# Constant matrices and small parameters from single transfers, clearing stages folded into their neighbours, and another load order in front of one projection

## The diff under test

- The constant matrices of block 1 lie side by side in one DRAM tensor and go to one buffer (`Library`) that lives through block 1: the first two matrices before the input, the other columns in one transfer behind it. Those of blocks 2 and 3 go to a second buffer in one transfer at the start of the output projection of block 1. Matrices of which only 64 columns are used are stored with 64.
- All small parameters come in one transfer into one buffer (`par`), which the stages read in place. The loads and the waits on them are gone from every stage.
- The gate weights, the gate rows and the low-rank matrices of `rwkv_prepare` are also loaded during `entry`; SyncE waits for them in the normalisation behind it, before it issues the store of the hidden state.
- The three `clear` stages are gone; their memsets are done by GpSimd inside `gates`, `pz`, `pb` and `rwkv_prepare`.
- `pb` issues the weights of its first tile, then six pieces of the reload, the weights of its second tile, the other two pieces, and so on; ScalarE rounds a piece of weights and then the two pieces of input that belong to it.
- Two averaging matrices are replaced by ones with a factor: `unit` takes the factor (`share`) as the scale of its logarithm, and `rwkv_finish` multiplies by 64 in its product on VectorE.

```diff
+class Library:
+    def __init__(self, part, name, names):
+        self.names, self.starts, at = names, {}, 0
+        for n in names:
+            self.starts[n] = at
+            at += width_of(n)
+        self.columns = at
+        self.tile = part.sb(name, [P, at])
+
+    def __call__(self, n):
+        return self.tile[:, self.starts[n]:self.starts[n] + width_of(n)]
...
+def parameter(dram, name):
+    at = 0
+    for n, size in PARAMETERS:
+        if n == name:
+            return dram["par"][:, at:at + size]
+        at += size
...
-    def load_matrices(self, eng, where, names, sem):
-        for i, n in enumerate(names):
-            j = NAMES.index(n)
-            eng.dma_start(where[:, i, :], self.dram["matrices"][j * P:(j + 1) * P, :]).then_inc(sem, 16)
-        return 16 * len(names)
...
# project
+                for k in range(j * per, (j + 1) * per if first and reload is not None else 0):
+                    nc.scalar.wait_ge(reloaded[k], 16)
+                    nc.scalar.activation(rounded(reload[1][:, k, :]), reload[1][:, k, :], ACT.Copy).then_inc(refreshed, 1)
...
-            if mode == "conv":
-                for j in range(4):
-                    sp.dma_start(params["taps"][:, j, :], extra["taps"][:, j, :]).then_inc(params_ready, 16)
...
-            if reload is not None:
-                kept, home = reload
-                for k in range(k_tiles):
-                    sp.dma_start(home[:, k, :], kept[:, k, :]).then_inc(reloaded[k], 16)
-
             def load(f, s, i):
                 sp.wait_ge(product_done, f + 1)
                 for j in range(pieces):
                     sp.dma_start(w[s][:, piece(j), :], w_view[:, piece(j), column(f)]).then_inc(w_ready[s][j], 16)
-            if incoming is None:
+            if reload is not None:
+                kept, home = reload
+                for f in range(n_tiles):
+                    for k in {1: range(6), 2: range(6, k_tiles)}.get(f, ()):
+                        sp.dma_start(home[:, k, :], kept[:, k, :]).then_inc(reloaded[k], 16)
+                    load(f, f % 2, 0)
+            elif incoming is None:
                 each_tile(sp, load)
...
+        @block.gpsimd
+        def _(pool):
+            for where in cleared:
+                nc.gpsimd.memset(where, 0.0)
...
# entry
-            part.load_matrices(sp, ident, ["ident"], loaded)
+            sp.dma_start(first.tile[:, 0:2 * P], dram["matrices_first"][:, 0:2 * P]).then_inc(loaded, 16)
             for t in range(1, NT1):
                 sp.dma_start(rows[:, t, :], dram["x"][0, (t - 1) * P:t * P, :]).then_inc(arrived[t], 16)
             sp.wait_ge(cleared, 1)
             sp.dma_start(rows[FRONT:P, 0, :], dram["meta_tokens"][:, :]).then_inc(arrived[0], 16)
+            sp.dma_start(dram["par"][:, :], dram["parameters"][:, :]).then_inc(loaded, 16)
+            early(sp)
+            sp.wait_ge(loaded, 32)
...
# delta_rule; the same in rwkv, mamba, gla and the other stages with matrices
-            part.load_matrices(sp, mt, names, S["loaded"])
             sp.dma_start(keep[0], keep[1]).then_inc(S["kept"], 16)
...
-            pe.wait_ge(S["loaded"], 16 * len(names))
...
# first_block
+            def early(sp):
+                with nc.allow_non_contiguous_dma(reason="24 columns of gates"):
+                    for to, at, n in ((0, 4 * D_A, 6), (6, P_A + P_B + P_C - H_C, 12), (18, 4 * D_A + 6, 6)):
+                        sp.dma_start(w_gates[:, :, to:to + n], w_view[:, :, at:at + n]).then_inc(rest_in, 16)
+                for i, n in enumerate(("gate_bias", "gate_log")):
+                    sp.dma_start(rows_gates[:, i, :], dram[n].to_broadcast([P, H_A + H_C])).then_inc(rest_in, 16)
+                sp.dma_start(first.tile[:, 2 * P:], dram["matrices_first"][:, 2 * P:]).then_inc(rest_in, 16)
+                sp.dma_start(lora[0:64, :], dram["rw_w2"][:, :]).then_inc(rest_in, 16)
+                sp.dma_start(lora[64:128, :], dram["rw_a2"][:, :]).then_inc(rest_in, 16)
+                sp.dma_start(w0[:, :], dram["rw_w0"][:, :]).then_inc(rest_in, 16)
...
-            clear(nc, dram, "c1", pool[:, :, :S1], hn[:, :, :S1])
-            gates(nc, dram, hn, decay, beta, dt)
+            gates(nc, dram, hn, decay, beta, dt, w_gates, rows_gates, (pool[:, :, :S1], hn[:, :, :S1]))
...
-            clear(nc, dram, "c3", pool[:, :, :S1])
-            project(nc, dram, "pb", hn, S1, w, P_A, KD, 17, C1, W1, pool, S1, 0, "shift", {"mu": dram["rw_mu"]}, spare=pool[:, 18:22],
-                    reload=(kept[:, :, S1:], hn_hi[:, :, S1:]), **split)
+            project(nc, dram, "pb", hn, S1, w, P_A, KD, 17, C1, W1, pool, S1, 0, "shift", {"mu": parameter(dram, "rw_mu")}, spare=pool[:, 18:22],
+                    reload=(kept[:, :, S1:], hn_hi[:, :, S1:]), cleared=(pool[:, 0:17, :S1],), **split)
...
# first_out
-                beside=[(dram["fixed"][:, i, :], matrix_of(dram, n)) for i, n in enumerate(("ones", "ident"))])
+                beside=[(dram["fixed"].tile[:, :], dram["matrices_later"][:, :])])
```

More of the change, by code:

```diff
@@ L58, in constant_matrices @@
         "after": r > c,
-        "from": r >= c,
         "neg_before": -1.0 * (r < c),
@@ L65, in constant_matrices @@
         "head_mean": (r // 64 == c // 64) / 64.0,
[L66 to L70, removed]
     }
@@ L80, in constant_matrices @@
     m["gla_shift"], m["gla_keep"] = shift, keep
+    near = lambda a: np.where(r < 64, a[:, :64], a[:, 64:])
+    join = []
     for l in range(LEVELS):
         b = 2 ** l
[L83 to L88, removed]
+        join.append(1.0 * ((r // (2 * b) == c // (2 * b)) & (r // b % 2 == 1) & (c // b % 2 == 0) | (r == c)))
+    for l in range(1, LEVELS - 1):
+        m[f"near{l}"] = near(join[l])
+    m["turned0"], m["ident64"] = near(join[0].T), near(1.0 * m["ident"])
     g = lambda tile, i: (tile * P + i) // 192
@@ L93, in constant_matrices, with pair, width_of @@
                 m[f"group{a}{b}"] = (g(a, r) == g(b, c)) / 192.0
-    return {k: np.broadcast_to(v, (P, P)).astype(np.float32) for k, v in m.items()}
-NAMES = list(constant_matrices())
+    return {k: np.broadcast_to(v, (P, v.shape[1])).astype(np.float32) for k, v in m.items()}
+FIRST_MATRICES = ["ident", "ones", "neg_ident", "upto_mid", "before_mid", "before", "upto", "after", "neg_before", "head_mean",
+                  "group00", "group01", "group10", "group11", "group12", "group21", "group22",
+                  "turned0", "ident64"] + [f"near{l}" for l in range(1, LEVELS - 1)]
+LATER_MATRICES = ["ones", "ident", "head_mean", "neg_from", "neg_ones", "before", "zeros", "gla_shift", "gla_keep"]
+PARAMETERS = (("norm_pre", 8), ("real", 1), ("dn_conv", 72), ("dn_norm", 6), ("mb_conv", 56), ("mb_conv_b", 14), ("mb_D", 6), ("mb_norm", 6),
+              ("rw_mu", 17), ("rw_a0", 4), ("rw_k_k", 4), ("rw_k_a", 4), ("rw_r_k", 4), ("rw_ln_w", 4), ("rw_ln_b", 4),
+              ("norm_post", 8), ("g_mix_2", 8), ("conv_w_2", 12), ("g_out_2", 8), ("g_mlp_2", 8), ("g_ple_2", 8), ("g_final_2", 8),
+              ("norm_mix_g_3", 8), ("sgu_norm_g_3", 4), ("gla_half", 2), ("gla_norm_g_3", 4), ("norm_mlp_g_3", 8))
+N_PARAMETERS = sum(n for _, n in PARAMETERS)
+class Library:
[8 more added lines that the diff above has]
+        return self.tile[:, self.starts[n]:self.starts[n] + width_of(n)]
+    def pair(self, n):
+        at = self.starts[n]
+        return self.tile[:, at:at + 2 * P].rearrange("p (a c) -> p a c", a=2)
+def width_of(n):
+    return 64 if n in ("turned0", "ident64") or n.startswith("near") else P
+def parameter(dram, name):
[4 more added lines that the diff above has]
+        at += size
 class Part:
@@ L249, in project @@
         if norm is not None and not split_already:
-            gains, gains_in = part.sb("gains", [P, k_tiles]), part.sem("gains_in")
+            gains = norm["gain"]
             if norm["sums"] is not None:
@@ L434, in _ @@
             finish = None
[L435 to L438, removed]
             if mode in ("conv", "shift"):
@@ L592, in _, with normalise @@
             finish_tiles(dve, split_weights, finish)
-def normalise(nc, dram, name, src, src0, gain, chunks, width, dst, add=False, scratch=None, beside=None):
+def normalise(nc, dram, name, src, src0, gain, chunks, width, dst, add=False, scratch=None, beside=None, awaited=None):
     with Part(nc, name, dram) as part:
-        mats = part.sb("mats", [P, 1, P])
-        gains = part.sb("gains", [P, KD])
+        ones, gains = dram["first"]("ones"), gain
         buffers = part.sb("square", [P, 2, KD, width]) if scratch is None else None
@@ L611, in _ @@
         def _(sp):
-            part.load_matrices(sp, mats, ["ones"], loaded)
-            sp.dma_start(gains[:, :], gain).then_inc(loaded, 16)
+            if awaited is not None:
+                sp.wait_ge(*awaited)
             if beside is not None:
@@ L646, in _ @@
                 for k in range(KD):
-                    mm = nc.tensor.matmul(total[:, c % 2, :width], mats[:, 0, :], square[c % 2][:, k, :],
```

(131 more changed lines are left out.)

229 lines of the change are left out of this document (77 added, 152 removed).

## The computation

```python
# block 1: three mixers over 16 meta tokens + 1024 tokens
hn = rms_norm(h, norm_pre)
p_a, p_b, p_c = split(hn @ w_in)
mixed = concatenate([gated_deltanet_group(p_a, dn_conv, ...),   # chunked delta rule, 6 heads of 128
                     rwkv7_group(p_b, rw_mu, ...),              # token shift, then a recurrence, 8 heads of 64
                     mamba2_group(p_c, mb_conv, ...)])          # chunked state space, 12 heads of 64
h = h + rms_norm(mixed @ w_out, norm_post)
# block 2: gated convolution and stick-breaking attention, feed-forward, gated embedding
# block 3: gated linear attention and spatial gating, feed-forward, final norm
```

## Baseline

| what | value |
|---|---|
| device time, median of 3 runs | 5021.25 us (5016.74 to 5024.23) |
| span of the profiled execution | 5014.0 us |
| TensorE matmuls busy | 4462.6 us (89%) |
| VectorE busy | 1957.0 us (39%) |
| ScalarE busy | 1544.5 us (31%) |
| GpSimd busy | 461.0 us (9%) |
| DMA, share of 16 engines | 15.2% (222.90 MB) |

### Profiler output for the unedited kernel

How to read it: one execution, slowest core, us unless ns; L and a number is a source line. 1 busy time by engine, 2 the same in 40 slices (tenths; PEclk the granted TensorE clock), 3 DMA queues, 4 the chain that set the end, 5 groups by cost and what they waited for, 6 DMA issues and landing times. The chain is left out here.

```text
span 5014.0 us, 73871 instructions
## 1 busy us (share of the span) xinstructions
PE 4462.6 (89%) x29107; PEld 3611.7 (72%) x29107; DVE 1957.0 (39%) x2928; ACT 1544.5 (31%) x2758; POOL 461.0 (9%) x368
## 2 busy tenths in 40 slices
PE   6968988977796996989999899999989968999998
PEld 5957887955793885857733678888767766788887
DVE  4534424334223555233244343333443164433433
ACT  3442224323223333221177332222332133321221
POOL 0014300022000110002033100000110001000001
PEclk8989999988896998989999999999999989999999
DMA  2110012111211002211100111111101121111112
GB/s 89 45 55 2 2 27 64 42 53 46 79 36 33 9 9 97 58 55 38 42 28 10 34 51 46 51 47 50 50 27 51 38 68 41 43 49 48 49 49 69
DMA packets 353465, 222.90 MB, mean 44 GB/s; under 512 B 27938, under 2 KB 334402, under 8 KB 353236
## 3 DMA queue, kind: packets, MB, share of 16 engines
q1 hardware_dynamic: 353236, 219.64, 15.2%
HBM read 174.69 MB, written 24.02 MB: 40 GB/s over the span
## 5 line engine op out<-in xcount | busy, mean ns | idle before, releaser
L2679 PE MATMUL ffp_acc<-ff_m_hi_rounded,ffp_w_hi_rounded 128*128 128x512 f32 x1024 | 399.8, 390 | 3.8 <-DVE ff_m_rounded L2749 3.8
L2679 PE MATMUL ffp_acc<-ff_m_hi_rounded,ffp_w_rounded 128*128 128x512 f32 x1024 | 399.4, 390 | 0.0
L2679 PE MATMUL ffp_acc<-ff_m_rounded,ffp_w_hi_rounded 128*128 128x512 f32 x1024 | 399.3, 390 | 0.0
L2679 PE MATMUL ffp_acc<-ff_inner_hi_rounded,ffp_w_hi_rounded 128*128 128x512 f32 x1024 | 398.3, 389 | 0.0
L2679 PE MATMUL ffp_acc<-ff_inner_hi_rounded,ffp_w_rounded 128*128 128x512 f32 x1024 | 398.3, 389 | 0.0
L2679 PE MATMUL ffp_acc<-ff_inner_rounded,ffp_w_hi_rounded 128*128 128x512 f32 x1024 | 398.3, 389 | 0.0
L2690 ACT ACTIVATE ffp_w_hi_rounded<-ffp_w 128x256 fp32r<-128x256 f32 x512 | 189.5, 409 | 442.1 <-DMA ffp_w<-w_mlp_dram 216.6
L2745 DVE TENSOR_TENSOR ffp_w_rounded<-ffp_w,ffp_w_hi_rounded 128x256 fp32r<-128x256 f32 x512 | 217.1, 463 | 132.0 <-ACT ffp_w_hi_rounded L2690 124.0
L2679 PEld LDWEIGHTS ffp_acc<-ff_m_hi_rounded,ffp_w_hi_rounded 128*128 128x128 f32 x1024 | 192.9, 188 | 47.2 <-issue 6.8
L2679 PEld LDWEIGHTS ffp_acc<-ff_m_rounded,ffp_w_hi_rounded 128*128 128x128 f32 x1024 | 192.8, 188 | 40.2
L2679 PEld LDWEIGHTS ffp_acc<-ff_m_hi_rounded,ffp_w_rounded 128*128 128x128 f32 x1024 | 192.9, 188 | 39.9
(11 more groups left out here) (599 smaller groups left out, 10297.7 us busy)
## 6 DMA issues: line engine op xcount, KB each, us to landing
ffp_w<-w_mlp_dram SPq DMA_DIRECT2D x256, 128.0 KB, 2.2
ffp_w<-w_up_dram SPq DMA_DIRECT2D x128, 128.0 KB, 2.1
ffp_w<-w_down_dram SPq DMA_DIRECT2D x128, 128.0 KB, 2.2
pa_w<-w_in_dram SPq DMA_DIRECT2D x72, 128.0 KB, 2.5
pb_w<-w_in_dram SPq DMA_DIRECT2D x68, 128.0 KB, 2.5
p1o_w<-w_out_dram SPq DMA_DIRECT2D x32, 256.0 KB, 4.1
b1o_mix<-mix SPq DMA_DIRECT2D x16, 512.0 KB, 11.9
mamba_stage<-b_pool SPq DMA_DIRECT2D x9, 896.0 KB, 5.5
```

The source lines that it names most:

```text
L2679: mm = nc.tensor.matmul(acc[s][:, c, :], rounded(a[:, s, k, :]), rounded(b[:, k, at]), start=(k == 0 and i == 0), stop=(k == KD - 1 and i ...
```

## Timing with the edit

The kernel now needs 1.2% less time.

| | before | changed |
|---|---|---|
| device time, median | 5020.66 us (5016.74 to 5024.23, 4 runs) | 4951.93 us (4943.99 to 4961.16, 4 runs) |
| ratio to before | | 0.9876, 95% interval 0.9862 to 0.9890 |
| span of the profiled execution | 5014.0 us | 4954.6 us |
| TensorE matmuls busy | 4462.6 us | 4454.3 us |
| mean granted clock, share of 2.4 GHz | 0.936 | 0.942 |

The ratio stands for 62 us (0.0124 x 5020.66), the two medians are 69 us apart, and the spans 59 us. TensorE does the same 29107 matmuls in nearly the same busy time. What went is idle time at the starts of stages.

What follows compares the result with a forecast made beforehand. It took most of the program to be bound by TensorE, unchanged, with gains only at stage starts waiting on SyncE's late transfers. Savings of 59 us less 2 of costs gave 57 us, or 4964 us, between 4946 and 4984.

Steps and rivals of the forecast that it cites:

- Gates: Start of gates: first matmul could come where the clearing stage began, 46.3 instead of 56.36, saving 10 us.
- Delta rule, mamba, RWKV recurrence: Starts of these stages: without their matrix loads, 7.5, 6.5 and 5.9 us less, landing time included.
- The `pb` projection: Start of pb: weights first, first reloaded piece rounded about when before, TensorE following piece by piece, 11 us less.
- Taps of the `pd` projection: Start of pd: tap loads go but the 3.2 MB store ahead stays, so only 1 of 6 us saved.
- Smaller starts: Savings at rwkv_prepare 4.8 us, rwkv_finish 2.8, gla 2.7, taps of pa 2.1, second clearing stage 1.7.
- The seven single gains: Seven smaller stage starts, each about 0.45 us less, 3 us in all.
- What stood against it: Costs: larger transfer ahead of the output projection's weights, about 1.5 us, and some delay in entry, 0.5 us.
- the strongest way to a slower end: Early transfers delay the hidden-state store, normalisation ends 20 us later, starts bound otherwise: about 5032 us; chance of slower 0.02.

## Afterwards

### Why the prediction was right

**The cause.** The kernel became 62 us faster (ratio 0.9876), and the main cause is that stages no longer start with their own loads of matrices and small operands. With just the loads of the gates, the delta rule, mamba, the low-rank step of RWKV and the RWKV recurrence put back at the stage starts, TensorE stood idle 33.6 us longer there, and the kernel took 4988.5 us, or 0.9934 of the time before: half of the gain was gone. Waiting with the reload until behind the first weights in the `pb` projection is worth 6.8 us, and folding the three clearing stages 6.2 us; both were put back alone and read at the stage starts. The operands at the end of RWKV (3.7 us), the taps of the first projection (1.6 us) and the matrices of the gated linear attention (2.6 us) are read from the traces, and were not undone. The forecast was 4964 us, by a sum of such starts worth 57 us; the changed kernel took 4951.9 us (median).

**Gates: forecast 10 us, measured 10.3.** Of it 6.2 us are the loads and 3.1 us the clearing stage, by undoing each alone; the last 1 us was not told apart. The step that the first matmul would come where the clearing stage began was right: 46.24 us, where the memset began at 46.09 before.

**Delta rule, mamba, RWKV recurrence: forecast 7.5, 6.5 and 5.9 us, measured 8.0, 7.4 and 5.9.** The issue time of 6.04, 5.11 and 5.85 us in the trace before was the larger part. The timeline of before shows the rest for the first two, where GpSimd makes the first product and waits for what SyncE issued last, in mamba two small operands behind the matrices:

```profile
353.92 0.82 POOL L1281 TENSOR_TENSOR delta_dec<-delta_mats,b_decay 128x384 f32<-128x384 f32 x1 [305.05 <-DMA delta_mats<-matrices_dram]
...
1038.27 0.43 SPq L1893 DMA_DIRECT2D mamba_par<-mb_D_dram  x1
1038.74 0.43 SPq L1894 DMA_DIRECT2D mamba_par<-mb_norm_dram  x1
```

In the delta rule the last matrix was there 353.92 - (346.20 + 6.04) = 1.7 us after the end of the issues. In mamba the two small operands took another 0.43 us of SyncE each, and GpSimd began its product, released by the second, at 1040.46 us, 1.3 us after the end of its issue. In the RWKV recurrence the next load landed as late after its own issue as before (2.7 and 2.8 us), so only the issue time was won. Packing alone would not have done it: with the same number of bytes in one transfer at the start of each of these stages, 13.1 us of 22.1 us stayed lost, since 0.85 MB took 5.96 us from issue to use. The Trainium skill, "DMA: Bandwidth & Descriptors", section "Anatomy of one DMA — SWDGE (gpsimd) path", gives about 2.0 us plus the bytes at 436 GB/s for transfers issued by GpSimd; the estimate by it for 0.85 MB is 3.95 us. These transfers were issued by SyncE, with other transfers right behind them, and took longer, so here the measured 5.96 us decides.

**The `pb` projection: forecast 11 us, measured 9.4.** The mechanism was right: with the weights issued ahead of the reloaded input, TensorE now follows the reload piece by piece. The mis-sized term is when the first piece is ready. The forecast took it to be rounded as early as before, 6.4 to 7.5 us after the start of the clearing stage, and its 11 us put the first matmul at 6.6 us, where the rounding has hardly begun. The rounding started 7.0 us after the start of the stage, since four pieces of weights are issued ahead of the piece (1.92 us of SyncE), and TensorE began another 1.2 us later, when ScalarE had rounded it: at 8.2 us. So 0.6 us of what was missing is the later arrival, and the other microsecond is the rounding, which the sum left out. Putting the reload back ahead of the weights alone cost 6.8 of the 9.4 us.

**Taps of the `pd` projection: forecast 1 of 6 us, measured nothing.** Five small loads stood between the store of the mixer's output and the first weights. They are gone, and the weights arrive as late as before. The timeline of before at this place, and then that of the changed kernel:

```profile
774.38 0.37 SPq L358 DMA_DIRECT2D mix<-b_pool  x1
774.80 4.26 SPq L361 DMA_DIRECT2D pd_taps<-mb_conv_dram  x4
779.10 1.24 SPq L363 DMA_DIRECT2D pd_bias<-mb_conv_b_dram  x1
780.70 5.31 SPq L377 DMA_DIRECT2D pd_w<-w_in_dram  x8
785.54 1.33 ACT L329 ACTIVATE pd_w_hi_rounded<-pd_w 128x256 fp32r<-128x256 f32 x4 [14.45 <-DMA pd_w<-w_in_dram]
```

```profile
758.62 0.37 SPq L385 DMA_DIRECT2D mix<-b_pool  x1
759.34 9.97 SPq L389 DMA_DIRECT2D pd_w<-w_in_dram  x8
770.37 1.72 ACT L355 ACTIVATE pd_w_hi_rounded<-pd_w 128x256 fp32r<-128x256 f32 x4 [15.12 <-DMA pd_w<-w_in_dram]
```

ScalarE gets the first weights 785.54 - 774.38 = 11.2 us after the issue of the store, and 770.37 - 758.62 = 11.7 us now, though their issue began 6.3 us after it before and 0.7 us now. What sets the time is the store of 3.2 MB ahead of them: it landed 9.6 us after its issue before and 11.0 us now, and in the changed kernel the 16 DMA engines were busy without a break from 761 to 771 us. The Trainium skill, "DMA: Bandwidth & Descriptors", section "Queues, rings and completion order", states that all transfers issued by SyncE share one ring on each of the DMA engines, whose descriptors are consumed in ring order; the two traces agree.

**Smaller starts: forecast 4.8 us for the low-rank step, 2.8 for the end of RWKV, 2.7 for the gated linear attention, 2.1 for the taps of the first projection and 1.7 for the second clearing stage; measured 4.9, 3.7, 2.6, 1.6 and 1.2.** For the end of RWKV the timelines of before and of the changed kernel show it in the idle time of TensorE ahead of its first matmul:

```profile
1931.66 2.71 PE L1770 MATMUL rwend_ps<-b_pool,rwend_mats 128*128 128x352 f32 x4 [5.21 <-DMA rwend_par<-rw_ln_b_dram]
```

```profile
1882.34 2.10 PE L1731 MATMUL rwend_ps<-b_pool,b_first 128*128 128x352 f32 x3 [1.53 <-PEq L151]
```

The seven single gains, forecast at 3 us, show in no start by more than 0.7 us (ahead of the gated embedding, 3.4 to 2.7 us); where the stage waits for weights or for a row sum anyhow, they were hidden.

**What stood against it: forecast 1.5 us ahead of the output projection, measured 1.8, and 0.5 us in the first stage, where nothing was left of it.** TensorE waits 25.0 instead of 23.2 us ahead of the output projection. About 1.0 us of it lies behind the larger transfer of matrices (11.8 instead of 10.8 us from its issue to the first matmul), and 0.8 us in the end of the stage ahead, whose cause is not shown. The store of the hidden state, which the forecast named as the strongest way to a slower end (a normalisation that ends some 20 us later), was held up: it was issued at 23.67 instead of 19.66 us. The normalisation began 1.0 us later and ended as early as before (its last matmul at 39.9 against 39.8 us), since the store is not what it waits for last.

**What the sum leaves over.** The starts add up to about 53 us less idle time, and the stages themselves to about 6 us less, as the sum over all differences between the two profiled executions (59 us). These 6 us can't be put down to the change: single stages went either way (`pb` 5.2 us and `mamba` 2.8 us shorter, `pd` 4.0 us and the delta rule 1.9 us longer), and in the four kernels with one part undone, with the same code in most of these stages, they came out otherwise again. Nor is the change ruled out as a cause. `mamba` took 188.6 us before, at a mean granted clock of 0.82 (a mix of its two levels, 0.50 and 1.00 of 2.4 GHz), and 181.1 to 186.0 us at 0.84 to 0.87 in all five kernels with the change, so a part of the gain may come by way of the clock; each of these kernels has one profile. So the forecast of 57 us came nearer to the 62 us than its terms deserve: the starts gave 4 us less than the sum, and what made up for it, like the spread of the changed kernel's runs over 17 us, is not explained by the starts.

### What to carry to other kernels

A stage that begins with its own loads pays for each issue (here 0.47 us) and then for the landing of the last one (1.3 to 2 us), in full, if the engine that bounds it needs the data first; load constants while another stage computes, and count what is at the start of a stage, not the bytes. Packing alone recovers the issue time but not the landing: here at most 9 of 22 us. And before counting a removed load as a gain, look at what stands ahead of its neighbours in the queue: behind a 3 MB store it was worth nothing.

### What the runs showed of the hardware

A long stream of the same matmuls ran at one of two paces, at a granted clock of 1.00 (2.4 GHz) in both cases, and held it over the whole stage once the clock was at that level. The view by windows, for the matmuls of `pd` alone, of the kernel before and then of the changed kernel (us, matmuls and their number, weight loads, ScalarE, granted clock, DMA share, GB/s):

```profile
797.00:837.00 40.00, 40.00 (x253) 40.00 (x253) 4.20 (x4) 1.00 0.20 47
```

```profile
797.00:837.00 40.00, 40.00 (x247) 40.00 (x246) 4.17 (x4) 1.00 0.22 52
```

253 or 247 matmuls of 352 columns in 40 us, that is 0.158 or 0.162 us each, 2.4% apart: 4.0 us over `pd` (162.1 and 166.1 us). In two of the projections the code did not set it. `pa` took 208.9 us in the changed kernel and 213.0 us in the kernel with the reload of `pb` put first, which differs from it only behind `pa`; `pd` took 166.1 us in the changed kernel and 162.0 to 162.6 us in three of the kernels with one part undone. For `pb` the six profiles leave it open: it was slow in both kernels that issue the reload first (201.8 and 201.4 us) and fast in all four that issue the weights first (196.4 to 197.6 us). That can be chance, as in `pa` and `pd`, or 5 us of the gain belong to the order of the loads; the times can't decide it, since the kernel with the reload first and the changed kernel have the same ratio to the kernel before, 0.9876, with 95% intervals of 20 and 14 us. What sets the pace stays open. It hides differences of a few microseconds between kernels: the 6.2 us of the clearing stages show in the rows and not in the times.
